# State-space stage: the clamped differences under the exponents on ScalarE instead of VectorE

## Time and profile before

| | |
|---|---|
| median of 3 runs | 4870.25 us (4869.03 to 4871.58) |
| profiled execution, its own time | 4877.77 us |
| its span in the profile | 4876.0 us |
| TensorE (matmul) busy over the span | 3735.7 us (77%) |
| VectorE busy | 3001.0 us (62%) |
| ScalarE busy | 1874.8 us (38%) |
| GpSimd busy | 913.2 us (19%) |

### The profile page before, as it was taken

How to read it: one execution, slowest core, us unless ns; L and a number is a source line. 1 busy time by engine, 2 the same in 40 slices (tenths; PEclk the granted TensorE clock), 3 DMA queues, 4 the chain that set the end, 5 groups by cost and what they waited for, 6 DMA issues and landing times. The chain is left out here.

```text
span 4876.0 us, 50815 instructions
## 1 busy us (share of the span) xinstructions
PE 3735.7 (77%) x19462; PEld 3175.7 (65%) x19462; DVE 3001.0 (62%) x4312; ACT 1874.8 (38%) x2611; POOL 913.2 (19%) x590
## 2 busy tenths in 40 slices
PE   7998676567899675886749996886765999756577
PEld 5787565457888574774648885674654988634466
DVE  5454498547778329997367775525864026578844
ACT  4122110425677214665137665424543222222222
POOL 2333222011111001000111110221112332233311
PEclk8998788888999787998879998898887999977789
DMA  4332322347999320001459998220033222133351
GB/s 133 100 111 84 133 74 75 126 167 252 346 354 352 112 68 26 10 10 36 150 186 348 351 350 277 69 76 13 20 124 100 94 85 100 64 130 108 112 189 44
DMA packets 363849, 677.47 MB, mean 139 GB/s; under 512 B 59287, under 2 KB 215191, under 8 KB 358488
## 3 DMA queue, kind: packets, MB, share of 16 engines
q1 hardware_dynamic: 334280, 565.41, 34.0%
q0 software_dynamic: 29328, 108.81, 6.7%
HBM read 551.59 MB, written 122.55 MB: 138 GB/s over the span
## 5 line engine op out<-in xcount | busy, mean ns | idle before, releaser
L1622 DVE TENSOR_TENSOR w_lo<-w_raw,w_hi 128x1536 fp32r<-128x1536 f32 (+1 forms) x344 | 642.9, 1904 | 206.3 <-ACT w_hi L1616 205.8
L1616 ACT ACTIVATE w_hi<-w_raw 128x1536 fp32r<-128x1536 f32 (+1 forms) x352 | 563.9, 1606 | 277.8 <-DMA w_raw<-in_exp_w_down 114.8
L185 PE MATMUL ps<-uT_hi,w_hi 128*128 128x512 f32 (+1 forms) x976 | 391.8, 401 | 19.7 <-POOL w_lo L370 17.2
L186 PE MATMUL ps<-uT_lo,w_hi 128*128 128x512 f32 (+1 forms) x976 | 384.8, 394 | 0.0
L187 PE MATMUL ps<-uT_hi,w_lo 128*128 128x512 f32 (+1 forms) x976 | 384.5, 394 | 0.0
L185 PE MATMUL ps<-w_hi,xT_hi 128*128 128x384 f32 x1024 | 351.4, 343 | 25.7 <-DVE xT_lo L1754 15.8
L187 PE MATMUL ps<-w_hi,xT_lo 128*128 128x384 f32 x1024 | 344.6, 337 | 0.0
L186 PE MATMUL ps<-w_lo,xT_hi 128*128 128x384 f32 x1024 | 344.6, 336 | 0.0
L185 PE MATMUL ps<-w_hi,uT_hi 128*128 128x256 f32 (+1 forms) x1024 | 295.6, 289 | 33.3 <-POOL w_lo L370 26.5
L185 PE MATMUL ps<-w_hi,y_hi 128*128 128x512 f32 x640 | 252.9, 395 | 82.1 <-DVE w_lo L370 82.1
L187 PE MATMUL ps<-w_hi,uT_lo 128*128 128x256 f32 (+1 forms) x1024 | 296.3, 289 | 0.0
(11 more groups left out here) (460 smaller groups left out, 9400.9 us busy)
## 6 DMA issues: line engine op xcount, KB each, us to landing
w_raw<-in_exp_w_gate SPq DMA_DIRECT2D x128, 768.0 KB, 8.5
w_raw<-in_exp_w_up SPq DMA_DIRECT2D x128, 768.0 KB, 5.9
w_raw<-in_exp_w_down SPq DMA_DIRECT2D x96, 1024.0 KB, 12.4
w_raw<-in_ssd_w_in SPq DMA_DIRECT2D x21, 1024.0 KB, 5.7
rows<-csD SPq DMA_DIRECT2D x8, 2048.0 KB, 14.5
KD<-kst POOLq DMA_DIRECT2D x12, 1024.0 KB, 4.2
K<-KD SPq DMA_DIRECT2D x12, 1024.0 KB, 4.8
y_raw<-yD SPq DMA_DIRECT2D x24, 512.0 KB, 8.8
```

Of the source, the lines that this page charges most:

```text
L185: e.matmul(out, a.hi, b.hi, start=start, stop=False)
L186: e.matmul(out, a.hi, b.lo, start=False, stop=False)
L1616: e.activation(wsp[n % NSPLIT].hi[:, 0:w], raw[n % NRAW][:, 0:w], ACT.Copy).then_inc(*w_hi.inc())
L1622: e.tensor_tensor(o.lo[:, 0:w], raw[n % NRAW][:, 0:w], o.hi[:, 0:w].bitcast(F32), ALU.subtract).then_inc(*done.inc())
```

```diff
 def fetch_rows(e, c):
     if c >= 2:
-        e.wait_ge(*ex_v.at(4 * (c - 1)))
+        e.wait_ge(*ex_r.at(4 * (c - 1)))
...
-    def exponents_v(e, n):
-        c, g = n // 4, n % 4
-        if g == 0:
-            e.wait_ge(*r_in[c % 2].landed(c // 2 + 1))
-        if n >= 3:
-            e.wait_ge(*y_mm.at(n - 2))
-        for h in range(8):
-            k = e.tensor_scalar(dec[n % 3][:, h, :], rr[c % 2][:, g * 8 + h, :], cs[:, c, g * 8 + h:g * 8 + h + 1], 0.0,
-                                ALU.subtract, ALU.min)
-        k.then_inc(*ex_v.inc())
...
-        exponents_v(e, 0)
         weights_v(e, 0)
-        exponents_v(e, 1)
         for n in range(32):
             c, g = n // 4, n % 4
-            if n + 2 < 32:
-                exponents_v(e, n + 2)
             off_v(e, n)
...
     def exponents_a(e, n):
-        e.wait_ge(*ex_v.at(n + 1))
-        e.activation(dec[n % 3][:], dec[n % 3][:], ACT.Exp).then_inc(*ex_a.inc())
+        c, g = n // 4, n % 4
+        if g == 0:
+            e.wait_ge(*r_in[c % 2].landed(c // 2 + 1))
+        if n >= 3:
+            e.wait_ge(*y_mm.at(n - 2))
+        for h in range(8):
+            k = e.activation(dec[n % 3][:, h, :], rr[c % 2][:, g * 8 + h, :], ACT.Relu, scale=-1.0,
+                             bias=cs[:, c, g * 8 + h:g * 8 + h + 1])
+        k.then_inc(*ex_r.inc())
+        e.wait_ge(*ex_r.now())
+        e.activation(dec[n % 3][:], dec[n % 3][:], ACT.Exp, scale=-1.0).then_inc(*ex_a.inc())
```

More of the change, by code:

```diff
@@ L2871, in phase_ssd @@
     cb_mm, off_mm, st_mm, y_mm = (P.sem(n) for n in ("cb_mm", "off_mm", "st_mm", "y_mm"))
-    ex_v, ex_a, cb_v, w_v, off_1, off_2 = (P.sem(n) for n in ("ex_v", "ex_a", "cb_v", "w_v", "off_1", "off_2"))
+    ex_r, ex_a, cb_v, w_v, off_1, off_2 = (P.sem(n) for n in ("ex_r", "ex_a", "cb_v", "w_v", "off_1", "off_2"))
     y_add, y_gate, st_add, sq_a, std_a, n_v = (P.sem(n) for n in ("y_add", "y_gate", "st_add", "sq_a", "std_a", "n_v"))
```

## The result

| | before | after |
|---|---|---|
| median, measured side by side | 4869.64 us (4862.74 to 4871.58, 4 runs) | 4829.88 us (4827.81 to 4841.72, 4 runs) |
| profiled execution, its own time | 4877.77 us | 4828.52 us |
| its span | 4876.0 us | 4826.7 us |

The ratio is 0.9926, with a 95% interval of 0.9907 to 0.9945. The medians differ by 39.8 us; 26 us were forecast, and the time lies inside the range, near its lower end.

A forecast was written before the change was run, and what follows sets the result against it. VectorE was taken to set the pace inside a chunk and a transfer at its edge. About 3.5 us a chunk over seven and a half chunks gave 26 us, so 4870 - 26 = 4844 us, range 4826 to 4862 us.

The forecast's parts named there:

- the groups in the edge give nothing back: Two of a chunk's four groups, where VectorE waits anyway for the 10 us load of xb and transposes: only more idle time.
- The worth of the other two groups of a chunk: Two groups on VectorE's path: 1.6 us for the first, 1.6 to 2.2 us for the second, about 3.5 us a chunk.
- the second group's hold-up: Block behind GpSimd's xk product: falls on the next VectorE instruction reading only SBUF, after an eviction of about 0.7 us.
- ScalarE hides its new work: A group takes 3.4 us on ScalarE, under 5 us with squares and evictions in an 11 us step, made two steps ahead.
- the way to a slower end: Positive parts of 0.47 us, groups of 5 us, edge evictions queue: 3 us lost in seven edges, about 4890 us; slower 0.05.
- the first and the last chunk: Not counted separately: all seven and a half chunks taken at about 3.5 us each, 26 us together.

## Why the prediction was right, and which term was too small

**The cause, shown.** The forecast was 4844 us, 4826 to 4862; 4829.88 us were measured, so the gain was 39.8 us where 26 were counted. The kernel got faster because VectorE has less to do where it sets the pace of this phase, which is everywhere but in the edges of the chunks. The edge of a chunk is the stretch from the issue of the loads of z and xb, once the chunk before is gated, to VectorE's restart on the product that TensorE makes behind the load of xb and the transposes. With the differences made on ScalarE and once more on VectorE, into a tile that nobody reads, the kernel took 4868.95 us, a ratio of 0.9995 to the kernel before: with VectorE's work back the gain is gone, though nothing reads what that work makes. At most 7 of the 39.8 us (the interval goes down to 0.9985) can be due to the exponentials' no longer waiting for VectorE.

**That the groups in the edge give nothing back** was forecast, and held. In a chunk with a load of xb, VectorE has to wait for the load and the transposes behind it. With the twelve groups of differences that fall into the edges (two of four in each of six chunks) alone back on VectorE the kernel took 4833.59 us, a ratio of 0.992 (0.9906 to 0.9933), beside 0.9926 (0.9907 to 0.9945) with all on ScalarE: no loss clear of the noise. VectorE's wait at the restarts took up their time, 31.7 us instead of 41.0.

**The worth of the other two groups of a chunk** was forecast as 1.6 us for the first and 1.6 to 2.2 for the second, which stood behind a product of GpSimd, 3.5 us together. The stretch from VectorE's restart after the load of xb to the next load of z went from 30.1 to 26.3 us on average, 3.8 us. With the twelve groups outside the edges of the same chunks alone back on VectorE that stretch took 29.8 us again and the kernel 4852.28 us, a ratio of 0.9958 (0.9945 to 0.9972). TensorE's granted clock, 0.77 of full speed over the phase before and 0.80 after, is not what shortened the stretch: in this kernel the six chunks took 29.77 to 29.79 us at means of 0.75 and of 0.83 alike. That the second group's hold-up would fall on the next VectorE instruction that reads only SBUF, behind an eviction, was forecast too, and the rows show it. Before, VectorE from the differences on:

```profile
4463.17 4.82 DVE L3013 TENSOR_SCALAR dec<-rows,cs 128x128 f32<-128x128 f32 x8
4467.90 0.68 DVE L3034 TENSOR_TENSOR yo<-ps,ecs 128x512 f32<-128x512 f32 x1
4468.69 0.69 DVE L3038 TENSOR_TENSOR yo<-yo,xk 128x512 f32<-128x512 f32 x1
4469.30 0.28 DVE L3021 TENSOR_TENSOR cb<-ps,tri 128x128 f32<-128x128 f32 x1
```

After, GpSimd, ScalarE and VectorE in the same step:

```profile
4476.98 4.07 POOL L3174 TENSOR_TENSOR xk<-xs,dsk 128x2048 f32<-128x2048 f32 x1
...
4478.23 2.43 ACT L3108 ACTIVATE dec<-rows,cs 128x128 f32<-128x128 f32 x8
4478.69 0.68 DVE L3023 TENSOR_TENSOR yo<-ps,ecs 128x512 f32<-128x512 f32 x1
...
4479.47 2.12 DVE L3027 TENSOR_TENSOR yo<-yo,xk 128x512 f32<-128x512 f32 x1
...
4481.52 0.28 DVE L3010 TENSOR_TENSOR cb<-ps,tri 128x128 f32<-128x128 f32 x1
```

GpSimd's product runs until 4481.05. The eviction from PSUM (L3023) takes its 0.68 us beside it. The addition that reads only SBUF (L3027) is held up instead of the differences and ends just after the product. Before, the product ended at 4466.52 and `cb` came 2.78 us later; after, 0.47 us later. That is 2.3 us from the second group. With the first group's 1.6 us it makes 3.9 us, near the 3.8 us measured; this is one chunk, and it leaves out that GpSimd's product itself took 4.07 us after and 3.61 before. The Trainium skill, page "SBUF — State Buffer", section "SBUF: two separate sides", calls the pair of ports that VectorE and GpSimd share an exclusive lock, held for a whole instruction and wanted by a VectorE instruction with two SBUF inputs; these rows agree: 2.12 us for the addition that takes 0.69 us undisturbed, and no delay for the eviction.

**That ScalarE hides its new work** was forecast, and held, though its instruction was taken too small: 272 ns was the nearest row and it took 387 ns, still under the 0.47 us assumed for the way to a slower end, which no row showed. Eight of them overlap and take 2.43 us, and a group with the exponential takes 3.5 us, where 3.4 were counted. ScalarE still waits 121.4 us for the gated y, and VectorE waited for the exponential only in the first step. That way, a group of 5 us that delays the evictions, didn't come.

**The term that was too small** is the first and the last chunk. The sum took all chunks as alike, "about 3.5 us a chunk; over seven and a half chunks", which gives one and a half chunks at the ends 5 us. In the profiled executions the start gave 11.1 us and the last chunk 3.9, 15 us. The start is read from the store of cs to the first load of z that follows a gated chunk. With the eight groups of the ends alone back on VectorE, the start took 60.8 us instead of 50.0 and the kernel 4846.33 us (0.9949). With VectorE making the differences again for nobody it took 58.5 us, so 8.5 of the 11.1 us are VectorE's time; whether the other 2.6 are the dropped hand-over wasn't tested. The start has no work to hide the groups behind: VectorE and GpSimd (POOL) before, around the landing of the first rows (the last row is the first restart after TensorE):

```profile
4276.37 3.61 POOL L3175 TENSOR_TENSOR xd<-xf,dst 128x2048 f32<-128x2048 f32 x1
4278.21 6.60 DVE L3013 TENSOR_SCALAR dec<-rows,cs 128x128 f32<-128x128 f32 x8 [9.12 <-DMA rows<-csD]
4279.94 3.61 POOL L3180 TENSOR_TENSOR xk<-xs,dsk 128x2048 f32<-128x2048 f32 x1
...
4287.07 4.05 DVE L3013 TENSOR_SCALAR dec<-rows,cs 128x128 f32<-128x128 f32 x16
...
4295.36 1.65 DVE L3013 TENSOR_SCALAR dec<-rows,cs 128x128 f32<-128x128 f32 x8
4301.82 0.69 DVE L3034 TENSOR_TENSOR yo<-ps,ecs 128x512 f32<-128x512 f32 x1 [4.81 <-PE ps L2955]
```

Three groups, 10.65 us of VectorE, stand in the way before the first step's eviction, and the first of them takes 6.60 instead of 1.65 us beside GpSimd's opening products. After, in the same place:

```profile
4277.81 2.38 DVE L3013 TENSOR_TENSOR dec<-dec,cb 128x1024 f32<-128x1024 f32 x1 [9.10 <-ACT dec L3112]
4280.11 0.68 DVE L3023 TENSOR_TENSOR yo<-ps,ecs 128x512 f32<-128x512 f32 x1
...
4289.86 0.69 DVE L3023 TENSOR_TENSOR yo<-ps,ecs 128x512 f32<-128x512 f32 x1 [4.41 <-PE ps L2955]
```

From the store of cs (4269.12 before, 4264.93 after) to that restart it is 32.7 us before and 24.9 after, 7.8 us; the rest of the first chunk gives the other 3.3 us, near the 3.8 us of the chunks behind it. With the ends at 15 instead of 5 us the sum would have been some 36 to 38 us, beside 39.8 us measured. So the mechanism was forecast rightly and its size too small; the range was wide enough to hold the time, 4 us above its lower end.

**Where the other half of VectorE's time went.** The differences took 84.8 us of VectorE in the phase, of which 32 groups at 1.65 us undisturbed would be 52.8; by this reckoning the other 32.0 us were hold-ups. Of the 84.8 us, 19.6 came back as longer durations of three unchanged lines and 17.0 as waiting, 9.9 for TensorE at the edges and 7.1 for the load of z. Left are 48.2 us, beside the 43.0 us by which the phase is shorter; 3.5 us of the difference are a wait for TensorE before the first `cb`, which the kernel before didn't have, and the rest is spread over smaller items.

**What stays open.** The two profiled spans differ by 6.3 us outside this phase, 4.2 of them ahead of it. That stretch is the same in all six kernels and ended between 4261.7 and 4279.1 us in their traces; what makes it vary is open.

## What to carry to other kernels

Moving work off the engine that sets the pace is worth what it took outside the stretches in which that engine waits for something else; find those stretches by the marks that end them, and count the work that lies in them as nothing, as long as it fits into the wait. Count the first and last rounds of a loop by themselves: what a steady round hides behind a load can stand fully on the path where the loop starts or no load is fetched. An instruction's hold-up behind another engine need not go with the instruction: here some 32 us of hold-ups went and 19.6 us came back on three other lines. See what comes next on the engine and whether it is held up too.

## What the hardware showed that was not expected

A ScalarE instruction of 128x128 with its bias taken from a column took 387 ns, where the copy of 128x128 out of PSUM elsewhere in the program took 272 ns. Eight of them in a row took 2.43 us, so they start 0.29 us apart; the eight VectorE instructions that they replace took 1.65 us. The Trainium skill, page "ScalarE: Activation LUTs", section "What ACT_TABLE_LOAD costs", gives about 280 ns + 0.833 ns per element for an activation with a column as bias, which by that rule is an estimate of 387 ns at 128 elements, and says that neighbours overlap by some 93 ns; both agree with these rows. The number of table loads in the phase stayed at 15, so Relu beside Exp cost none.

The edge of a chunk varied between 15.8 and 18.7 us over the six kernels, with the same load in it. TensorE's granted clock goes with it: in the ten edges under 16 us its mean was 0.78 to 0.79 of full speed, in the other 26 it was 0.63 to 0.72, but for one of 16.2 us at 0.78. These means lie between the two levels, 1.2 and 2.4 GHz (0.5 and 1), and the clock was not changed by itself, so that it sets the length of an edge is not shown. The rest of a chunk, from VectorE's restart to the next load of z, repeated to 0.02 us over six chunks in the two kernels that give VectorE the differences outside the edges back, once in ScalarE's place and once for nobody, but spread over 1.3 us (25.6 to 26.9) in the kernel after. So a difference of 1 us says nothing here at a single edge, and in the rests only as a mean over the chunks.
